# The scan's products in one eight-core encoder kernel: zero-padded full-row matmuls or row tiles of one head each

## The diff under test

The vectors in `arn` lose the zero halves, and every product of one head reads that head's 64 rows alone (K = 64), as a row tile. The two heads alternate as the innermost loop in `grams`, `next_state` and `outputs`. One Gram matmul now gives both inner products (y) of one head and not one inner product of both heads, so the Gram banks go by direction and head; VectorE masks out of two banks at a time, and the first factors of the solver wait for the third mask. The second low-rank products take 64 rows of `pair_cols`, which shrinks from 6 to 4 columns of 128. The memsets of `arn` go, and its third buffer no longer lies in `x_tok`, so that `x_rows` loads without a wait.

```diff
             def second_lora(b, f, n):
-                mm(bank(b), pair_cols[:, 2 * f + n, :], lora[:, f, :], start=True, stop=True).then_inc(projected, 1)
+                mm(bank(b), pair_cols[head(n), f, :], lora[head(n), f, :], start=True, stop=True).then_inc(projected, 1)
...
             def grams(q):
...
-                for y_ in range(2):
-                    for n in range(NDIR):
-                        for c in range(NCH):
-                            last = mm(ps[:, 2 + 2 * y_ + n, wide(c)], both_vectors(q, n, c),
-                                      arn[q % 3][:, n, c, y_].rearrange("p h s -> p (h s)"), start=True, stop=True)
-                        last.then_inc(gram, 1)
+                for n in range(NDIR):
+                    for c in range(NCH):
+                        for h in range(2):
+                            last = mm(ps[:, 2 + 2 * n + h, wide(c)], both_vectors(q, n, c)[head(h)],
+                                      arn[q % 3][head(h), n, c].rearrange("p y s -> p (y s)"), start=True, stop=True)
+                    last.then_inc(gram, 1)
...
             def first_factors(q):
                 pe.wait_ge(start_in, q + 1)
+                pe.wait_ge(gram_in, 4 * q + 3)
...
             def from_values(p, j):
-                for n in range(NDIR):
-                    c = chunk(n, j)
-                    for h in range(2):
+                for h in range(2):
+                    for n in range(NDIR):
+                        c = chunk(n, j)
...
             def from_state(p, j):
-                for n, h in lanes:
-                    c = chunk(n, j)
-                    last = mm(ps[solved_rows(c), h, x_col], arn[p % 3][:, n, c, 0, h, :], states[:, j, n, :],
-                              start=False, stop=True, skip_group_check=True)
+                for h in range(2):
+                    for n in range(NDIR):
+                        c = chunk(n, j)
+                        last = mm(ps[solved_rows(c), h, x_col], arn[p % 3][head(h), n, c, 0, :], states[head(h), j, n, :],
+                                  start=False, stop=True, skip_group_check=True)
...
             def next_state(p, j):
-                for h in range(2):
-                    for n in range(NDIR):
-                        c = chunk(n, j)
+                for n in range(NDIR):
+                    c = chunk(n, j)
+                    for h in range(2):
...
             def outputs(p):
-                for h in range(2):
-                    for j in range(1, CPS):
-                        for n in range(NDIR):
-                            c = chunk(n, j)
-                            last = mm(ps[head(h), c % 2, cell(c)], states[:, j, n, :], arn[p % 3][:, n, c, 1, h, :],
+                for j in range(1, CPS):
+                    for n in range(NDIR):
+                        c = chunk(n, j)
+                        for h in range(2):
+                            last = mm(ps[head(h), c % 2, cell(c)], states[head(h), j, n, :], arn[p % 3][head(h), n, c, 1, :],
...
-                for h in range(2):
-                    for n in range(NDIR):
-                        for c in range(NCH):
+                for n in range(NDIR):
+                    for c in range(NCH):
+                        for h in range(2):
                             last = mm(ps[head(h), c % 2, cell(c)], vu[:, n, c, h, :], gx[p % 2][:, 1, n, c, h, :],
...
             def products(r, n):
-                if r < 3 and n == 0:
-                    dve.wait_ge(cleared, 3 + r)
...
-                for h, (lo, hi) in enumerate(halves):
-                    own(V.tensor_tensor(a[lo:hi, n, :, 0, h, :], chunks(t_kk[lo:hi]), chunks(s_exc[n][lo:hi]), ALU.mult))
-                    last = V.tensor_tensor(a[lo:hi, n, :, 1, h, :], chunks(r_all[lo:hi, r, :]), chunks(s_inc[n][lo:hi]), ALU.mult)
-                    if not h:
-                        own(last)
+                own(V.tensor_tensor(a[:, n, :, 0], chunks(t_kk), chunks(s_exc[n]), ALU.mult))
+                last = V.tensor_tensor(a[:, n, :, 1], chunks(r_all[:, r, :]), chunks(s_inc[n]), ALU.mult)
...
                 def part(y_, n):
-                    dve.wait_ge(gram, 4 * q + 2 * y_ + n + 1)
-                    msk = ct[...].unsqueeze(1).broadcast_to([P, 2 * NCH, C])
-                    V.tensor_tensor(gx[q % 2][:, y_, n].rearrange("p c h s -> p (c h) s"),
-                                    ps[:, 2 + 2 * y_ + n, :].rearrange("p (e s) -> p e s", e=2 * NCH), msk, ALU.mult).then_inc(gram_in, 1)
+                    dve.wait_ge(gram, 2 * q + n + 1)
+                    msk = ct[...].unsqueeze(1).unsqueeze(1).broadcast_to([P, 2, NCH, C])
+                    V.tensor_tensor(gx[q % 2][:, y_, n].rearrange("p c h s -> p h c s"),
+                                    ps[:, 2 + 2 * n:4 + 2 * n, :].rearrange("p h (c y s) -> p h c y s", c=NCH, y=2)[:, :, :, y_], msk,
+                                    ALU.mult).then_inc(gram_in, 1)
...
-            G.memset(arn[0], 0.0).then_inc(cleared, 1)
...
-            for n in range(1, 3):
-                G.memset(arn[n], 0.0).then_inc(cleared, 1)
```

More of the change, by code:

```diff
@@ L232, in encoder_trunk @@
         lora = area("lora", [P, 3, TOK])
-        pair_cols = area("pair_cols", [P, 6, P])
+        pair_cols = area("pair_cols", [P, 4, P])
         gbt = area("gbt", [P, P])
@@ L263, in encoder_trunk @@
         kb = tiles_of("kb", NDIR, NCH, P)
-        arn = [tiles_of(f"arn{n}", NDIR, NCH, 2, 2, C)[:] for n in range(2)]
-        arn.append(x_tok[:].rearrange("p g (c y h s) -> p g c y h s", c=NCH, y=2, h=2))
+        arn = [tiles_of(f"arn{n}", NDIR, NCH, 2, C)[:] for n in range(3)]
         kbn = [tiles_of(f"kbn{n}", NDIR, PAIRS, 4, C) for n in range(2)]
@@ L565, in _ @@
                 if i == KT - 2:
-                    sp.wait_ge(states_out, KT - 2)
                     sp.dma_start(x_tok[:], x_rows).then_inc(rows_in, 16)
@@ L665, in _ @@
             chunk = lambda n, j: j if n == 0 else CPS - 1 - j
-            lanes = [(n, h) for n in range(NDIR) for h in range(2)]
             head = lambda h: slice(h * C, (h + 1) * C)
@@ L683, in key_scales @@
                 for x in range(2):
-                    last = mm(ps[:, 6 + x, 0:HT], pair_cols[:, 4 + x, :], key_inv[:], start=True, stop=True)
+                    last = mm(ps[:, 6 + x, 0:HT], pair_cols[:, 2 + x, :], key_inv[:], start=True, stop=True)
                 last.then_inc(key_mm, 1)
             def second_lora(b, f, n):
-                mm(bank(b), pair_cols[:, 2 * f + n, :], lora[:, f, :], start=True, stop=True).then_inc(projected, 1)
+                mm(bank(b), pair_cols[head(n), f, :], lora[head(n), f, :], start=True, stop=True).then_inc(projected, 1)
             def lora_rates(r, banks=(6, 7)):
@@ L1252, in _ @@
             turn_group(GROUPS - 1)
-            pe.wait_ge(cleared, 6)
+            pe.wait_ge(cleared, 3)
             own_rows(P_DOWN1, FT, f_hi, f_lo, 0, lambda p: pe.wait_ge(ff_ready, FT + p // 2 + 1))
@@ L1844, in part @@
                 def part(y_, n):
-                    dve.wait_ge(gram, 4 * q + 2 * y_ + n + 1)
-                    msk = ct[:, K_GM + n * P + y_ * C:K_GM + n * P + (y_ + 1) * C].unsqueeze(1).broadcast_to([P, 2 * NCH, C])
-                    V.tensor_tensor(gx[q % 2][:, y_, n].rearrange("p c h s -> p (c h) s"),
-                                    ps[:, 2 + 2 * y_ + n, :].rearrange("p (e s) -> p e s", e=2 * NCH), msk, ALU.mult).then_inc(gram_in, 1)
+                    dve.wait_ge(gram, 2 * q + n + 1)
+                    msk = ct[:, K_GM + n * P + y_ * C:K_GM + n * P + (y_ + 1) * C].unsqueeze(1).unsqueeze(1).broadcast_to([P, 2, NCH, C])
+                    V.tensor_tensor(gx[q % 2][:, y_, n].rearrange("p c h s -> p h c s"),
+                                    ps[:, 2 + 2 * n:4 + 2 * n, :].rearrange("p h (c y s) -> p h c y s", c=NCH, y=2)[:, :, :, y_], msk,
+                                    ALU.mult).then_inc(gram_in, 1)
                 part(0, 0)
@@ L1959, in stage @@
                     output_low(i - 2)
-            dve.wait_ge(cleared, 3)
             pair_columns(0)
@@ L2213, in systems_across @@
                     pool.wait_ge(next_mm, LEVELS * q)
-                else:
-                    pool.wait_ge(cleared, 5)
                 for g in range(4):
@@ L2332 @@
     proj_w = arr(rw_rkv)[0][[1, 0, 2]].reshape(3 * KT, P, D)
-    pair_w = np.zeros((KT, P, 6, P), np.float32)
+    pair_w = np.zeros((KT, P, 4, P), np.float32)
     for f, w in enumerate((rw_wB, rw_aB)):
@@ L2337 @@
         for n in range(NDIR):
-            pair_w[:, n * C:(n + 1) * C, 2 * f + n] = w[n].transpose(1, 0, 2)
+            pair_w[:, n * C:(n + 1) * C, f] = w[n].transpose(1, 0, 2)
     sel_w = np.zeros((P, KT, C), np.float32)
@@ L2343 @@
             for half in range(2):
-                pair_w[m, half * C + 2 * m + h, 4 + half, h * HEAD:(h + 1) * HEAD] = 1.0
+                pair_w[m, half * C + 2 * m + h, 2 + half, h * HEAD:(h + 1) * HEAD] = 1.0
```

## The computation

```python
def _wkv_scan(r, w, k, v, a, b, reverse):
    def step(S, inp):
        r_t, w_t, k_t, v_t, a_t, b_t = inp
        sa = jnp.einsum('bhij,bhj->bhi', S, a_t)
        S = S * w_t[:, :, None, :] + sa[..., None] * b_t[:, :, None, :] + v_t[..., None] * k_t[:, :, None, :]
        return S, jnp.einsum('bhij,bhj->bhi', S, r_t)
...
w_log = w0[:, None, None, :] + jnp.einsum('nbtr,nrd->nbtd', jnp.tanh(jnp.einsum('btd,ndr->nbtr', xw, wA)), wB)
a = jax.nn.sigmoid(a0[:, None, None, :] + jnp.einsum('nbtr,nrd->nbtd', jnp.einsum('btd,ndr->nbtr', xa, aA), aB))
...
y = (_wkv_scan(r4, dec4[0], kd4[0], v4, -kk, kk * a4[0], reverse=False)
     + _wkv_scan(r4, dec4[1], kd4[1], v4, -kk, kk * a4[1], reverse=True))
```

## The kernel as it stood

| | before |
|---|---|
| time, median of 3 runs | 936.5 us (933.39 to 938.08) |
| profiled execution, its time / span of its slowest core | 937.51 us / 935.6 us |
| spans of the eight cores | 917.3 to 935.6 us |
| busy PE / PEld / DVE / ACT / POOL | 780.5 / 605.8 / 539.6 / 447.0 / 130.5 us |
| mean granted TensorE clock, die 0 / die 1 | 0.920 / 0.928 |
| chain that ended last: PE / DVE / ACT / issue | 39% / 11% / 5% / 2% of the span |

### Profiler output for the unedited kernel

One profiled execution on the slowest core, in us unless ns is written; L12 is line 12 of the kernel. 1 busy time (PEld: TensorE's weight loads), 2 busy tenths in 40 slices (PEclk: granted clock), 3 DMA queues, 4 the chain that ended last, 5 costly groups with the idle time before them and its releaser, 6 DMA issues.

```text
span 935.6 us, 22384 instructions; the slowest of 8 cores (917.3 to 935.6 us)
## 1 busy us (share of the span) xinstructions
PE 780.5 (83%) x9670; PEld 605.8 (65%) x9670; DVE 539.6 (58%) x1013; ACT 447.0 (48%) x815; POOL 130.5 (14%) x182
## 2 busy tenths in 40 slices
PE   3799975778899888988895999999996768488886
PEld 1499964456576665766574999999884636344443
DVE  0387846534354544644335877776445655589985
ACT  1455442333354434542335555555436644676764
POOL 0000014331423324231000000000002332000000
PEclk9889997898897989999798899999997989799998
DMA  8996431643535335353132466655660434478881
GB/s 263 332 326 210 137 135 59 199 141 112 195 99 200 119 131 173 122 186 137 51 142 64 152 183 184 182 180 180 205 201 23 136 135 136 133 257 281 292 280 70
DMA packets 37826, 157.72 MB, mean 169 GB/s; under 512 B 4448, under 2 KB 6304, under 8 KB 31200
## 3 DMA queue, kind: packets, MB, share of 16 engines
q1 hardware_dynamic: 37728, 156.29, 51.2%
HBM read 155.85 MB, written 0.26 MB: 167 GB/s over the span
## 4 chain that ended last, share of the span: by engine, by line
PE 39%; DVE 11%; ACT 5%; issue 2%; POOLq 0%; POOL 0%; ACTq 0%; DVEq 0%
PE ps L1080 6%; DVE split_w L1665 5%; PE ps L1180 5%; PE ps L1118 5%; PE ps L1119 5%; PE ps L1120 5%; PE ps L938 2%; PE ps L1247 2%; ACT split_w L1265 1%; PE ps L588 1%; PE ps L925 1%; PE ps L884 1%; ACT squares L1499 1%; DVE up_rows L2182 1%; PE ps L1211 1%
## 5 line engine op out<-in xcount | busy, mean ns | idle before, releaser
L1665 DVE TENSOR_TENSOR split_w<-raw_w,split_w 128x1024 fp32r<-128x1024 f32 x174 | 212.9, 1235 | 64.3 <-ACT split_w L1265 63.0
L1265 ACT ACTIVATE split_w<-raw_w 128x1024 fp32r<-128x1024 f32 x184 | 192.9, 1054 | 77.2 <-PE ps L1080 30.8
L1118 PE MATMUL ps<-h_hi,split_w 128*128 128x256 f32 x352 | 100.0, 284 | 0.0
L1119 PE MATMUL ps<-h_lo,split_w 128*128 128x256 f32 x352 | 99.6, 283 | 0.0
L1120 PE MATMUL ps<-h_hi,split_w 128*128 128x256 f32 x352 | 99.6, 283 | 0.0
L1247 PE MATMUL ps<-split_w,ho_hi 128*66 128x512 f32 x176 | 58.0, 412 | 12.8 <-DVE split_w L1665 9.3
L1118 PEld LDWEIGHTS ps<-h_hi,split_w 128*128 128x128 f32 x352 | 67.7, 192 | 0.4 <-DVE h_lo L2028 0.4
L1119 PEld LDWEIGHTS ps<-h_lo,split_w 128*128 128x128 f32 x352 | 67.6, 192 | 0.0
L1120 PEld LDWEIGHTS ps<-h_hi,split_w 128*128 128x128 f32 x352 | 67.6, 192 | 0.0
L639 PE MATMUL ps<-x_split,split_w 128*128 128x256 f32 x192 | 56.3, 293 | 7.0 <-DVE x_split L1705 7.0
L1277 ACT ACTIVATE unit_row<-ps 128x256 f32<-128x256 f32 x48 | 18.2, 380 | 87.8 <-PE ps L588 79.0
(11 more groups left out here) (308 smaller groups left out, 1612.7 us busy)
## 6 DMA issues: line engine op xcount, KB each, us to landing
raw_w<-in_up SPq DMA_DIRECT2D x88, 512.0 KB, 4.6
late_unit<-in_ada_w SPq DMA_DIRECT2D x40, 1024.0 KB, 5.8
raw_w<-in_down SPq DMA_DIRECT2D x44, 512.0 KB, 4.7
raw_w<-in_proj_w SPq DMA_DIRECT2D x24, 512.0 KB, 10.6
first_unit<-in_ada_w SPq DMA_DIRECT2D x8, 1024.0 KB, 19.6
raw_w<-in_rw_o SPq DMA_DIRECT2D x8, 512.0 KB, 3.9
raw_w<-in_at_q SPq DMA_DIRECT2D x8, 512.0 KB, 3.5
raw_w<-in_at_o SPq DMA_DIRECT2D x8, 512.0 KB, 4.8
```

Of the source, the lines that this page charges most:

```text
L1118: mm(bank(up_bank(t, x)), wh[:, o:o + P], h_hi[:, k], start=(k == 0), stop=False)
L1119: mm(bank(up_bank(t, x)), wh[:, o:o + P], h_lo[:, k], start=False, stop=False)
L1265: A(split_w[:, piece_part[n], 0], raw_w[:, n % NRAW], ACT.Copy).then_inc(w_hi, 1)
L1665: V.tensor_tensor(split_w[:, piece_part[n], 1], raw_w[:, n % NRAW], split_w[:, piece_part[n], 0].bitcast(F32), ALU.subtract).then_inc(w_lo ...
```

## A guess before measuring

The chain of waits was taken to run mostly through TensorE, with VectorE between steps. Terms of 0.7 + 0.5 + 1.0 = 2.2 us a step over eight steps gave 17.6 us, cut to 16.5: 920 us, range 904 to 936 us.

## Timing with the edit

The kernel now needs 0.57% less time.

The changed kernel takes 928.26 us (median of 20 runs) against 933.74 us (median of 20 runs in the same series): ratio 0.9943, 95% interval 0.9927 to 0.9959. It is faster, by 0.57%, about a third of the 1.8% forecast. The profiled executions took 935.57 us after and 937.51 us before. In some executions, whatever the kernel, the cores of one die show a lower clock and the time is some per cent longer; the ratios leave these out, and where they were many, kernels are compared on cores 0 to 3, in the runs in which these four were free of it.

The account below looks back on a forecast made before the run.

Parts of the forecast that it names:

- the two row halves: TensorE matmuls on 64 rows each: claimed to overlap, as the solver's 32x32 matmuls do at 24 ns each.
- the outputs from the states: 12 TensorE matmuls on the chain of waits, 1.38 us a step: claimed to drop by about 0.7 us.
- the low-rank pair: Pair of second low-rank products on TensorE's chain, 1.10 us a step: claimed to drop by about 0.5 us.
- VectorE's products: Four on 64 partitions become two on 128: 1.92 to 0.81 us a direction; 1.0 of 2.2 us a step counted.
- The Grams bring nothing to the path: Grams halve in total, but VectorE's first and second masks still start 0.9 and 1.8 us after the start.
- the sum: Savings on the path: 0.7 + 0.5 + 1.0 = 2.2 us a step, 17.6 us over eight steps, cut to 16.5 us.
- its two terms: TensorE's savings a step: about 0.7 us on outputs from states, about 0.5 us on second low-rank products.
- The forecast's own way to the other side: No overlap: second mask 1.8 us later in eight steps, 14.4 us against VectorE's 8; about 943 us; slower 0.14.

## Looking back

### Why the prediction was wrong

The main cause: the change shortened TensorE's and VectorE's work much as forecast, but TensorE then waited more between its work, was granted a lower clock, and this took half or more of the saving back: 7.9 to 11.5 us by two estimates, 5.8 us of it shown by experiment. On one chip the mean span of the cores fell from 925.3 to 918.1 us only, while the mean granted clock fell from 0.923 to 0.904. When idle time of TensorE in the scan was filled with useless matmuls, the clock rose to 0.916 and the time of the slowest core fell from 927.07 to 921.25 us, against 932.66 us before.

- **Do the two row halves work at once?** The prediction said so from the 32x32 matmuls, and it held. At the full clock the Grams of a step take 2.06 us for 3.84, the outputs from the states 0.92 for 1.43, the low-rank pair 0.70 for 1.13 (medians over all cores, first start to last end). That is 0.5 us saved on the outputs for 0.7 forecast, and 0.4 us on a low-rank pair for 0.5. The Trainium skill, "TensorEngine Tiling (Array Packing)", section Key Properties, says that tiles operate independently and can load weights and multiply in parallel; the trace agrees, with a factor of 1.9 for the Grams and 1.6 for the other two.
- **VectorE's products**: 0.81 us forecast for a direction, 1.00 us measured, for 1.92 us. The kind of gain was right, the size a little high. The reason given for counting 1.0 us a step on the path, that TensorE waited 12.4 us for these products before the Grams, was a misreading: 10.1 us of it were one wait, before the Grams of the first pair, and 2.3 us one other. After the change these waits are 14.5 us, on the slowest core of that run.
- **The Grams bring nothing to the path**: held but for 0.3 us a step. The second mask, which waits for all of the Grams now and for half of them before, starts 2.1 us after the first Gram matmul, for 1.8 us. The first solver matmuls, before which TensorE did not idle, now find it idle for 1.05 us a step (mean over all cores). Of that, 0.74 us lie behind the point at which their operand was ready: they are the price of the change's new wait for the third mask, which the prediction left out. In the steps that the chain shows this wait is not on it, as the chain goes on through the masks, the norm's square and the variance; but it is idle time of TensorE.
- **Savings left out.** The other half of the outputs only lets the two heads alternate in the innermost loop, and takes 1.15 us for 1.90; the right sides from the states take 0.34 us for 0.46, three times a step; and the low-rank pair comes twice a step, of which the sum counted one.
- **The step that failed** is the sum: 2.2 us a step over eight steps, 17.6 us, cut to 16.5 us for other waits. Every term of it was a duration at the clock of the kernel before, and that the clock would stay was put in without a reason. But less work between the same waits is more idle time, and in this kernel the granted clock went down with it: before the first solver matmuls and the variance TensorE came to wait 14 us in all on the slowest core, for 2.4 us; in one step it was busy 5.18 of 7.20 us and then ran at 1.2 GHz for 6.8 us, where a 128x128 by 256 matmul took 1.22 us for 0.63 and the 32x32 group 0.58 for 0.38. The Trainium skill, "TensorE: Matmul & The Clock Gate", Part 1, says that the clock is throttled by default and that activity releases it; the filled changed kernel agrees, at 0.916 for 0.904, while the same filling in the kernel before, which idled less, left the clock at 0.919 for 0.923.
- **How much went back.** Within the runs of the changed kernel, a core whose clock was higher by 0.01 was done 6.0 us sooner. Taken to the clock of the kernel before, 0.0193 higher, its 918.1 us would be 906.6 us: 18.7 us less than before, near the 16.5 us forecast, of which 11.5 us were lost. This is an estimate from a line through cores. By the filled kernel, whose mean span is 4.9 us shorter at a clock 0.012 higher, it would be 7.9 us lost of 15.1 us saved, also an estimate, with the filling's own delays in it. The filling shows 5.8 us of the loss by experiment, and the rest is not shown.
- **Which part cost the clock?** With the row tiles alone, on padded vectors and with VectorE's products as before, cores 0 to 3 had 923.8 us at 0.904, against 925.5 us at 0.923 for the kernel before: TensorE's part takes the whole fall of the clock, and 1.7 us are left of the 9.6 us forecast for its two terms. The whole change, on another chip, took 919.3 us on these cores, for 925.9 us before: some 5 us more come with VectorE's products, for 8 us forecast. That the row tiles as such, matmuls of 64 rows, are the whole cause of the lower clock, and not the idle time, is ruled out from two sides. The filled kernel keeps the row tiles, and its clock rises, to 0.916 of the former 0.923; a small share of theirs is not excluded. And with three of four matmuls of the Grams' second half, which lies in the shade of VectorE's masks, left out of the kernel before, which has no row tiles there, cores 0 to 3 took 931.4 us at 0.914, 5.9 us longer for about 9 us less work.

The forecast's own way to the other side, row halves that don't overlap, did not happen. Not settled is what exactly takes the clock down, the two waits of about 1 us or the sum of idle time in a step: no run moved the one without the other. With the Grams' matmuls left out of the kernel before only the wait before the variance grew, and the clock fell about half as far.

### What to carry to other kernels

Read the granted clock of a stretch next to its chain: in this kernel, where TensorE paces the scan but waits briefly in every step, work taken off it also took off its clock, and a saving in the shade was a loss of 5.9 us. Price a faster TensorE at the clock that the idler engine will get, or try to give the freed time useful work, such as matmuls of a later stage, which no run here did. Before a wait in a trace is counted as a gain of every step, see how many waits it is made of: 10.1 of 12.4 us were one. And a new wait that an edit brings in is part of its price, on the chain or not. Compare kernels at like clocks, by the span of a core against its clock, to see whether a change did its work.

### What the runs showed of the hardware

- Five matmuls without use in each of seven steps made a kernel 5.8 us faster (927.07 to 921.25 us); in the kernel before, where TensorE idled less there, the same five cost 12.1 us by the mean of cores 0 to 3.
- Row tiles of the two heads in the outputs write one PSUM bank, in different partitions, and still overlap: their matmuls start 7 ns apart, and 12 of them take 0.92 us, for 1.43 us as full rows with zero halves.
- Two column tiles that alternate overlap as well, with all 128 rows in use: 16 matmuls of 64 columns in 1.15 us, for 1.90 us when each tile's matmuls came in a row.
